# Second mixer: three query slabs as seven block products each, and most of the position bias loaded in an earlier stage

### What is the reference?

```python
def conv_ffn(h, w_up, conv_w, conv_b, w_down):        # first layer: FFN_DIM = 2816
    u = h @ w_up
    up = jnp.pad(u, ((0, 0), (CONV_W - 1, 0), (0, 0)))
    y = conv_b
    for j in range(CONV_W):
        y = y + up[:, j:j + S] * conv_w[j]
    gate, val = jnp.split(y, 2, axis=-1)
    return (jax.nn.silu(gate) * val) @ w_down

def dsa_attention(h, w_in, q_gain, k_gain, w_uv, w_out, rel_bias):   # second layer: 16 heads of 128
    ...
    proj = h @ w_in
    ...
    q, lat, qi, ki, wi = jnp.split(proj, [o1, o2, o3, o4], axis=-1)
    q = rms_norm(q.reshape(B, S, DSA_HEADS, DSA_LATENT), q_gain).astype(jnp.float32)
    k = rms_norm(lat, k_gain).astype(jnp.float32)
    ...
        _, sel = lax.top_k(isc, topk)
    ...
        logits = jnp.einsum('bqhd,bqkd->bqhk', qb, kg) * scale
        bias = rel_bias[t5_bucket(t[None, :, None] - sel)]
        logits = logits + jnp.swapaxes(bias, -1, -2).astype(jnp.float32)
    ...
```

### Which lines change?

Query slabs 2, 3 and 4 of the second mixer become seven products of half-size blocks, like the up slabs. VectorE makes four sums of the input and four of each slab, after the latent vectors and between its index work, ahead of top-k; in the loop it puts the block products together into rows in the memory that held the condition weights. ScalarE squares these rows and no longer copies them, and does so behind its read of the turned probabilities. The query slabs use six slots in turn instead of two, and are loaded in another order. Heads 0 to 3 of the position bias are read where all were before, since their place still holds the condition vector until then; heads 4 to 15 are read in step 6 of the first feed-forward stage, ahead of the step's condition tiles and of the up slabs of the next step. The third layer's mixer calls the same helpers as before under new parameters (left out below).

```diff
+COND_HEADS = D // T
...
+        Q_SLOT = (0, 1, 2, 3, 4, 0, 1, 5)
+        Q_SEVEN = (2, 3, 4)
+        q_block_x = [quarter_block(ada_slots_flat, n) for n in range(4)]
+        q_block_w = {p: [quarter_block(ada_slots_flat, 4 + 3 * (p - 2) + n) for n in range(3)] for p in Q_SEVEN}
+        q_work = ada_slots_flat[:, 13 * 512:16 * 512]
...
+        def query_rows(p):
+
+            if p in Q_SEVEN:
+                return q_work[:, p % 2 * 512:p % 2 * 512 + 512].rearrange("p (e t) -> p e t", e=2)
+            return qh[:, p % 2, :, :]
...
+            def load_bias(lo, hi):
+
+                for t in range(0, P, SKEW):
+                    sp.dma_start(bias1[t:t + SKEW, lo:hi, :],
+                                 bass.AP(tensor=rel_dram.tensor, offset=rel_dram.offset + lo * SKEW * NDIST + P - 1 - t,
+                                         ap=[[NDIST - 1, SKEW], [SKEW * NDIST, hi - lo], [1, T]])).then_inc(bias_loaded, 16)
...
+                    if l == 0 and n == 6:
+                        sp.wait_ge(rel_stored, 16)
+                        load_bias(COND_HEADS, H)
                     for v, k in ADA_STEPS[n]:
                         load_ada(l + 1, v, (k,))
...
             def load_q(p):
-                slot_free(p % 2)
-                load(p % 2, slot[p % 2][:, :, :], A["q_slabs"][p])
-
-            load_q(0)
-            load_q(1)
-            sp.wait_ge(rel_stored, 16)
+                s = Q_SLOT[p]
+                slot_free(s)
+                block_landed["q", p] = s, load(s, slot[s][:, :, :], A["q_slabs"][p])
+
+            for p in range(3):
+                load_q(p)
             sp.wait_ge(ada_used[KC - 1], bk(f"ada_used{KC - 1}").value())
-            for t in range(0, P, SKEW):
-                sp.dma_start(bias1[t:t + SKEW, :, :], bass.AP(tensor=rel_dram.tensor, offset=rel_dram.offset + P - 1 - t,
-                                                              ap=[[NDIST - 1, SKEW], [SKEW * NDIST, H], [1, T]]))\
-                    .then_inc(bias_loaded, 16)
-            for p in range(2, H // 2):
+            load_bias(0, COND_HEADS)
+            for p in (3, 4, 7, 5, 6):
                 load_q(p)
             sp.wait_ge(p_ready, 4)
...
+            def seven(s, u, sums, x, x_made, frees=None, by_token=False):
+
+                w, flat = slot[s], PS[:, 2 * u:2 * u + 2, :].rearrange("p b n -> p (b n)")
+                b11, b21, b22 = hT[:, 0:HALF, 0:P], hT[:, HALF:KC, 0:P], hT[:, HALF:KC, P:T]
+
+                def product(r, a, b, frees=None):
+                    for k in range(HALF):
+                        lhs, rhs = (b[:, k, :], a[:, k, :]) if by_token else (a[:, k, :], b[:, k, :])
+                        last = mm(flat[:, r * P:(r + 1) * P], lhs, rhs, start=k == 0, stop=k == HALF - 1, skip_group_check=True)
+                        if k == 0 and frees is not None:
+                            last.then_inc(slot_used[frees], 1)
+                    return last
+
+                arrived(s)
+                fill(u)
+                product(0, w[:, 0:HALF, 0:P], b11, frees=frees)
+                product(1, w[:, HALF:KC, 0:P], b21)
+                pe.wait_ge(block_x_ready, x_made)
+                pe.wait_ge(block_w_ready, bk("block_w_ready").next())
+                product(2, sums[1], x[1])
+                product(3, sums[0], x[0]).then_inc(block_half, 1)
+                product(4, w[:, 0:HALF, P:2 * P], x[2])
+                product(5, sums[2], b22)
+                product(6, w[:, HALF:KC, P:2 * P], x[3]).then_inc(unit_full[u], 1)
+
             def project_q(p):
 
                 u = 3 if p == 1 else 0
-                arrived(p % 2)
+                if p in Q_SEVEN:
+                    seven(Q_SLOT[p], 0, q_block_w[p], q_block_x, 1, frees=Q_SLOT[p - 1])
+                    return
+                s = Q_SLOT[p]
+                arrived(s)
                 fill(u)
-                project(2 * u, p % 2, 0, hT, first_frees=(p - 1) % 2 if p else None)
-                project(2 * u + 1, p % 2, 1, hT).then_inc(unit_full[u], 1)
+                project(2 * u, s, 0, hT, first_frees=Q_SLOT[p - 1] if p else None)
+                project(2 * u + 1, s, 1, hT).then_inc(unit_full[u], 1)
...
             def query_sums(p):
 
                 b = p % 2
-                was_read(3 if p == 1 else 0)
+                if p in Q_SEVEN:
+                    pe.wait_ge(rows_squared, p - 1)
+                else:
+                    was_read(3 if p == 1 else 0)
                 if p >= 2:
                     pe.wait_ge(qrs_ready, p)
...
-                turn(p, frees=1 if p == 5 else None)
+                turn(p, frees=Q_SLOT[7] if p == 5 else None)
...
             def read_q(p):
                 b = p % 2
                 u = 3 if p == 1 else 0
+                if p in Q_SEVEN:
+                    skip(0)
+                    act_e.wait_ge(unit_read[0], bk("unit_full0").value())
+                    act_e.activation(sq[:, 2 * b:2 * b + 2, :], query_rows(p), ACT.Square, scale=DL ** -0.5)\
+                        .then_inc(rows_squared, 1)
+                    return
...
-                if p < 6:
+                if p < 6 and p + 2 not in Q_SEVEN:
                     read_q(p + 2)
                 read_p(p)
+                if p + 2 in Q_SEVEN:
+                    read_q(p + 2)
...
+            def block_x_sums(x, h_made):
+
+                dve.wait_ge(h_ready, h_made)
+                b11, b12, b21, b22 = (hT[:, k * HALF:(k + 1) * HALF, t * P:(t + 1) * P] for k in range(2) for t in range(2))
+                link(dve.tensor_tensor(x[0], b12, b11, ALU.subtract))
+                dve.tensor_tensor(x[2], b22, b12, ALU.subtract)
+                link(dve.tensor_tensor(x[1], b22, x[0], ALU.subtract))
+                dve.tensor_tensor(x[3], b21, x[1], ALU.subtract).then_inc(block_x_ready, 1)
+
+            def block_w_sums(slab, sums):
+
+                s, landed = block_landed[slab]
+                dve.wait_ge(slot_loaded[s], landed)
+                w, (s1, s2, s4) = slot[s], sums
+                a11, a12, a21, a22 = (w[:, k * HALF:(k + 1) * HALF, m * P:(m + 1) * P] for m in range(2) for k in range(2))
+                link(dve.tensor_tensor(s1, a21, a22, ALU.add))
+                dve.tensor_tensor(a21, a11, a21, ALU.subtract)
+                link(dve.tensor_tensor(s2, s1, a11, ALU.subtract))
+                dve.tensor_tensor(s4, a12, s2, ALU.subtract).then_inc(block_w_ready, 1)
+
+            def block_collect(u, region, out_rows, work):
+
+                flat = PS[:, 2 * u:2 * u + 2, :].rearrange("p b n -> p (b n)")
+                low, high = out_rows // P, work // P
+
+                def two(ap):
+                    return ap.rearrange("p (x t) -> p x t", x=2)
+
+                def spread(ap):
+                    return ap.unsqueeze(1).to_broadcast([P, 2, P])
+
+                def rows(n, k=1):
+
+                    at = out_rows + n * P if n < 4 else work + (n - 4) * P
+                    return region[:, at:at + k * P]
+
+                pair_of = region.rearrange("p (n t) -> p n t", t=P)[:, low:high + 1:high - low, :]
+                u2 = rows(4)
+                dve.wait_ge(block_half, bk("block_half").next())
+                link(dve.tensor_copy(rows(5), flat[:, 0:P]))
+                link(dve.tensor_tensor(pair_of, two(flat[:, P:3 * P]), spread(rows(5)), ALU.add))
+                full(u)
+                link(dve.tensor_tensor(two(rows(6, 2)), two(flat[:, 3 * P:5 * P]), spread(u2), ALU.add))
+                dve.tensor_tensor(rows(1, 2), flat[:, 5 * P:7 * P], rows(6, 2), ALU.add)
+                dve.tensor_tensor(rows(3), flat[:, 3 * P:4 * P], rows(7), ALU.add).then_inc(unit_read[u], 1)
+                dve.wait_ge(unit_read[u], bk(f"unit_full{u}").value())
+                return region[:, out_rows:out_rows + 4 * P]
...
+            block_x_sums(q_block_x, 3 * KC)
+            block_w_sums(("q", 2), q_block_w[2])
...
             skip(0, 2)
+            block_w_sums(("q", 3), q_block_w[3])
...
                     dve.tensor_copy(fm[:, 3:5, :], PS[:, 4:6, 0:T]).then_inc(unit_read[2], 1)
+                    block_w_sums(("q", 4), q_block_w[4])
...
-            skip(0, 7)
+            skip(0)
             skip(3)
-            dve.wait_ge(bias_loaded, 16 * (P // SKEW))
+            dve.wait_ge(bias_loaded, 16 * 2 * (P // SKEW))
             masked(0)
             logits(0)
             masked(1)
             probabilities(0)
             for p in range(H // 2):
+                if p + 2 in Q_SEVEN:
+                    block_collect(0, q_work, p % 2 * 512, 1024)
+                elif p < 6:
+                    skip(0)
                 if p < 7:
                     logits(p + 1)
```

More of the change, by code:

```diff
@@ L357, in build @@
         turn_full = sem("turn_full")
+        rows_squared = sem("rows_squared")
         o_scaled = sem("o_scaled")
@@ L1096, in _ @@
             index(3)
+            def seven(s, u, sums, x, x_made, frees=None, by_token=False):
```

(48 more changed lines are left out.)

### Where does the old version spend its time?

How to read it: one execution, slowest core, us unless ns; L and a number is a source line. 1 busy time by engine, 2 the same in 40 slices (tenths; PEclk the granted TensorE clock), 3 DMA queues, 4 the chain that set the end, 5 groups by cost and what they waited for, 6 DMA issues and landing times.

```text
span 1064.3 us, 17778 instructions
## 1 busy us (share of the span) xinstructions
PE 1053.3 (99%) x7253; PEld 966.2 (91%) x7253; DVE 807.7 (76%) x1511; ACT 331.0 (31%) x793; POOL 22.3 (2%) x74
## 2 busy tenths in 40 slices
PE   9999999999999999999999999999999999999997
PEld 6888889999999887888999999998899899999997
DVE  5588969899898757543899898887795398787755
ACT  2255432111111425663311111127354332222101
POOL 1020210000000000000000000000000000000000
PEclk9999999999999999999999999999999999999999
DMA  9989776689686823272688687764241445742411
GB/s 376 414 307 363 284 274 240 258 288 373 242 330 256 178 27 113 83 294 83 254 317 331 244 331 301 272 242 137 102 172 67 135 172 186 271 159 110 176 44 40
DMA packets 52003, 235.30 MB, mean 221 GB/s; under 512 B 7506, under 2 KB 10962, under 8 KB 37587
## 3 DMA queue, kind: packets, MB, share of 16 engines
q1 hardware_dynamic: 51776, 233.91, 59.2%
q10 hardware_dynamic: 146, 0.27, 0.1%
HBM read 232.71 MB, written 1.44 MB: 220 GB/s over the span
## 4 chain that ended last, share of the span: by engine, by line
PE 96%; DVE 3%; ACT 1%; issue 0%; POOL 0%; DVEq 0%; ACTq 0%; POOLq 0%
PE PS L742 35%; PE PS L672 13%; PE PS L788 13%; PE PS L700 8%; PE PS L856 6%; PE PS L685 4%; PE PS L1223 3%; PE PS L932 2%; PE PS L929 1%; PE PS L1317 1%; DVE x_and_columns L2155 1%; PE PS L1118 1%; PE PS L965 1%; PE PS L1162 1%; PE PS L983 1%; PE PS L920 1%
## 5 line engine op out<-in xcount | busy, mean ns | idle before, releaser
L788 PE MATMUL PS<-act,slots 128*128 128x256 f32 x704 | 159.4, 379 | 0.4 <-DVE act L2003 0.4
L1448 ACT ACTIVATE PS<-PS 128x128 f32<-128x128 f32 x180 | 53.5, 297 | 305.6 <-PE PS L742 305.6
L672 PE MATMUL PS<-hT,slots 128*128 128x256 f32 x656 | 145.2, 380 | 1.1 <-ACT ada_acc L1552 1.1
L788 PEld LDWEIGHTS PS<-act,slots 128*128 128x128 f32 x704 | 130.5, 190 | 17.3 <-DVE act L2003 1.2
L672 PEld LDWEIGHTS PS<-hT,slots 128*128 128x128 f32 x656 | 123.6, 190 | 19.5 <-issue 3.3
L742 PE MATMUL PS<-hT,slots 128*128 128x128 f32 x960 | 127.0, 275 | 0.0
L742 PE MATMUL PS<-oT,slots 128*128 128x128 f32 x960 | 126.8, 275 | 0.0
L742 PEld LDWEIGHTS PS<-hT,slots 128*128 128x128 f32 x960 | 119.6, 192 | 2.5
L1793 DVE CUSTOM_DVE_ANT_0 ada_slots<-ada_slots,ada_acc,pcol 128x1024 f32<-128x1024 f32 x96 | 121.5, 1280 | 0.0
L742 PE MATMUL PS<-oT,scratch 128*128 128x128 f32 x960 | 117.1, 275 | 0.0
L742 PEld LDWEIGHTS PS<-oT,slots 128*128 128x128 f32 x960 | 116.8, 192 | 0.0
(11 more groups left out here) (374 smaller groups left out, 1404.7 us busy)
## 6 DMA issues: line engine op xcount, KB each, us to landing
ada_slots<-in_ada_rows SPq DMA_DIRECT2D x144, 512.0 KB, 8.5
slots<-in_up_slabs SPq DMA_DIRECT2D x66, 1024.0 KB, 10.2
slots<-in_ffn_w_down SPq DMA_DIRECT2D x22, 1024.0 KB, 5.2
slots<-in_out_slabs SPq DMA_DIRECT2D x12, 1024.0 KB, 7.4
slots<-in_in_slabs SPq DMA_DIRECT2D x11, 1024.0 KB, 4.9
slots<-in_q_slabs SPq DMA_DIRECT2D x8, 1024.0 KB, 5.0
slots<-in_sb_slabs SPq DMA_DIRECT2D x7, 1024.0 KB, 18.5
ada_slots<-in_down_blocks SPq DMA_DIRECT2D x2, 2816.0 KB, 11.3
```

What stands on the lines that cost most here:

```text
L672: last = mm(PS[:, bank, half * T:half * T + T], slot[s][:, k, m * P:(m + 1) * P], x[:, k, :], start=k == 0, stop=k == KC - 1)
L788: last = mm(PS[:, c // 2, (c % 2) * T:(c % 2) * T + T], w[:, j_odd * D + c * P:j_odd * D + (c + 1) * P], act[:, j_odd, :], start=start and ...
L1448: act_e.activation(dst.rearrange("p (x t) -> p x t", x=copies), stem(at).unsqueeze(1).to_broadcast([P, copies, P]), ACT.Copy).then_inc(see ...
```

### How long did it take before?

| | before |
|---|---|
| time, median of 3 (lowest to highest) | 1066.6 us (1066.52 to 1066.61) |
| the profiled execution: its time, its span | 1066.03 us, 1064.3 us |
| granted TensorE clock, mean | 0.999 |
| TensorE busy | 1053.3 us (99%) |
| VectorE busy | 807.7 us (76%) |
| ScalarE busy | 331.0 us (31%) |
| chain that ended last: TensorE | 96% |
| main DMA queue | 233.91 MB, 59.2% of 16 engines' span |

### What happened to the run time?

Change in run time: +0.79%.

The kernel became slower: 1074.17 us (median of 6, 1074.0 to 1075.4) against 1066.41 us of the kernel before beside it (median of 6, 1065.24 to 1066.61). The ratio is 1.0079, 95% interval 1.0069 to 1.0088. The profiled execution took 1074.06 us, its span is 1072.3 us, 8.0 us more than before.

The account below looks back on a forecast made before the run. The prediction took TensorE to bound both changed stages: 1066.6 us, less 1.3 for block products, plus 5 for one wait behind the moved load, gives 1070.3. It predicted 1070.2 us, range 1065.0 to 1072.0.

Parts of the forecast that it names:

- The direction and the place: First feed-forward stage: the bias, issued ahead of two up slabs, lands them near 300 us, not 286; slower by over 0.2%: 0.66.
- about 5 us once: First feed-forward stage: VectorE's sums begun at 300.3 end at 305.3 us, so TensorE, needing them near 300, waits once.
- The rate of the load: Bias queue: 104 to 110 GB/s with all engines busy, so the moved 1.57 MB take about 14 us.
- The gain of the block products: Second mixer: three slabs at 6.25 instead of 6.91 us save 2.0 us, minus 0.7 us; net about 1.3 us.
- a wait of 0.2 to 0.3 us at the query sums: Head loop: query sums wait for VectorE's collection, then ScalarE's square; minus 0.7 us for three slabs.
- VectorE's sums ahead of top-k: Second mixer: these sums fall into VectorE's gaps there; no cost was counted for them.
- The other side: First feed-forward stage: slabs land before about 295 us, nothing waits, and the time is 1065.3 us; no separate chance given.

### Why was the prediction right in its mechanism and too small in its size?

**The direction and the place were right.** It was forecast that the moved bias load would fill the queue in step 6 of the first feed-forward stage, that the next pair of up slabs would land near 300 us instead of 286, and that TensorE would wait once. VectorE began its sums of the pair at 300.78 us, and no later pair of that stage made TensorE wait. With the load move alone on the kernel before, the time rose by 10.2 us (1076.11 against 1065.96); with the products alone it fell by 1.2 us. The main cause of the slower kernel is therefore the load, and the number that shows it is the +9.35 us that TensorE loses across this one slab pair.

**The step that failed is the size of that wait**, the term of "about 5 us once" in the sum 1066.6 - 1.3 + 5. It measured 9.35 us, so the time was 1074.2 us where 1070.2 was forecast. The term had two faults:

- Waiting cost 7.4 us, not 5: TensorE went on with the sums at 306.58 us where the kernel before did at 299.88, and it had been 0.7 us ahead. The profile shows 7.0 us of it as idle, 2.35 and 4.66. The forecast's own figures give 5.4 (sums that end at 305.3, wanted near 299.9), which it rounded to 5. VectorE began the sums 0.5 us later than reckoned. TensorE reached the place 0.7 us earlier in this execution, which lengthens the wait but not the kernel. The last 0.8 us is a chain that was left out: the products do not resume when VectorE's sums end (305.78 us). VectorE collects the products before only behind the sums (305.70 to 306.12 us), ScalarE's seeds for the accumulation follow that (306.16 to 306.45), and only then TensorE runs. The forecast followed the sums and not what is queued behind them on the same engine.
- The wait has an aftermath of 1.9 us that the forecast did not count. TensorE ran the next 16 records at a granted clock of 0.50, the 1.2 GHz level, after standing still for 2.35 us and again for 4.66 us with one product between; they took 3.76 us instead of 1.95. The Trainium skill, page "TensorE: Matmul & The Clock Gate", section "What's actually happening", says that the clock is gated by how busy the engine has been and knows the two levels 1.2 and 2.4 GHz; the trace agrees, with a granted clock of 0.50 behind the wait and 1.00 before it.

**The rate of the load was about right.** The forecast read 104 to 110 GB/s from the old place, where ten microseconds of the bias alone average 113 (365 to 375 us), and the new place gave 122. What makes it slow was not asked, and the runs found it: eight transfers into 16 partitions each. With 12 KB rows from a plain matrix into 16 partitions at a time the kernel took 1073.62 us; with 1 KB rows into all 128 partitions in one transfer 1064.79 us. The Trainium skill, page "SBUF — State Buffer", section "Door 1: The DMA port swizzle", says that bandwidth depends on how many of 16 ports the partitions reach, and gives 104 GB/s for partitions 0 to 15, which reach four. The trace comes close, with 113 GB/s for the bias alone on the queue; which ports a transfer reached, no run here shows.

**The gain of the block products came out near the forecast, in part by luck.** Forecast were 1.3 us for three slabs (0.66 us each, less a wait of 0.2 to 0.3 us at the query sums). The three turns of the loop became 0.47 to 0.49 us shorter, 1.43 us in all, so the wait was nearer 0.2 us; with the products alone the kernel measured 1.2 us faster. VectorE's sums ahead of top-k did not show on the chain, as forecast. Not forecast was that up slabs in the third layer come later in every kernel with these products, which costs 0.8 us in the changed kernel; in the profiled execution the early 0.7 us, which looks like scatter, happens to hide it.

**The other side did not happen.** The forecast named a second outcome, 1065.3 us, if the bias shared the DMA engines with the slabs behind it or went faster in the new place, so that the slabs landed before about 295 us. The queue moved only 103 to 131 GB/s while the slabs stood behind the bias, so neither happened. With the bias spread over four steps the slow transfers fitted into the queue's idle time and the kernel took 1065.32 us, so the stage could carry them, but not in one step.

### What carries over to other kernels?

A load moved to "where the queue has room" must be weighed in queue time, not bytes: here 1.57 MB took about 13 us (at 122 GB/s) because each transfer reached only 16 partitions, against some 4 us of idle queue in a step. Spread over four steps the same bytes cost nothing clear of the noise (1065.32 us against 1064.79 with the load left in its old place). When a wait opens in an engine that never waited, follow all that the releasing engine has queued behind the late work, and add what the clock takes afterwards.

### What did the runs show of the hardware that was not expected?

- The DMA engines showed as busy whether they moved much or little: their mean busy share, which in this profile can exceed 1, was 1.17 at 122 GB/s, while the bias moved (274.6 to 286.7 us), and 1.02 at 411 GB/s, while slabs and condition tiles did (288 to 300 us). The partitions of one transfer told the rate: 126 GB/s on average into 16 with rows of 12 KB, 345 to 368 into 128 with rows of 1 KB.
- Eight such transfers in a row on one queue did not add up, although together they reach all 128 partitions: the 1.57 MB went at the slow rate from the first transfer to the last, about 13 us.
- TensorE stood still for 7.0 us (2.35 and 4.66) and lost 9.35; a good part of the rest is that 16 records behind the hole ran at a granted clock of 0.50 (3.76 us against 1.95).
